# A decoder block's routing re-ordered, its expert loop nested, and the final normalisation moved into the loop's last step

## What was changed

1. Routing: the gate exponentials and placings of tiles 3 to 5 come together after the tile loop; the bias pieces move one tile earlier; the rank products alternate between two PSUM banks at the end; the table's columns are transposed before the gathered rows; the first low part is computed ahead of the table; the scatter of tile 5's entries comes behind the first gather.
2. All engines loop over 8 groups of 8 steps, and a group past the last step is skipped as a whole.
3. The last step (`more < 1`) fetches the 8 tiles before its own result is there, also gathers its own 128 rows (`redo[0]`), adds its result to them on chip, and gathers its tail's 32 rows (`redo[1]`) once the tail is added. All 10 pieces are normalised; the 8 tiles are stored, and then the two redone pieces are scattered over them.

```diff
+GROUP_STEPS = 8
+        def rank_bank(t):
+            return 2 if t in (NT - 4, NT - 2) else 7
+        redo = [place[3][:, 0:D], place[3][0:TAIL, D:2 * D]]
+        FINAL = [0, 1, NT] + list(range(2, NT)) + [NT + 1]
 # sync engine
-            with sp.Fori(0, MAXS) as j:
-                _, _, tail, before, more, _, e_next = load_step(sp, j)
+            with sp.Fori(0, MAXS // GROUP_STEPS) as group:
+                with sp.If(group * GROUP_STEPS < total):
+                    with sp.Fori(0, GROUP_STEPS) as nth:
+                        j = group * (GROUP_STEPS) + nth
+                        with sp.If(j < total):
+                            _, _, tail, before, more, _, e_next = load_step(sp, j)
...
+                            with sp.If(more < 1):
+                                wait_reg(sp, added, j * 16 + 32)
+                                wait_reg(sp, tadded, before * 16 + 16)
+                                wait_reg(sp, gsig_done, j * 2 + 2)
+                                wait_reg(sp, tup_mm, before + tail + 1)
+                                for t in range(NT):
+                                    sp.dma_start(fin[t], acc_t[t]).then_inc(rows_tile_in[t], 16)
+                                for t in range(NT):
+                                    sp.wait_ge(rows_tile_in[t], 32)
+                                sp.sem_inc(acc_read)
+                                for t in range(NT):
+                                    sp.wait_ge(fin_done, t + 1)
+                                    sp.dma_start(out_t[t], fin[t]).then_inc(stored, 16)
 # TensorE (its loop is nested in the same way)
-                if t >= 1:
+                if 1 <= t < NT - 4:
                     pe.wait_ge(rank_read, t)
+                if t > NT - 4:
+                    pe.wait_ge(rank_read, t - 1)
-            pe.wait_ge(rows_in, 16)
-            rows_turn()
             pe.wait_ge(columns_done, 1)
             for q in range(4):
                 last = tr(bank(0)[0:1, q * P:(q + 1) * P], tab_c[:, q:q + 1], ident[:])
             last.then_inc(columns_mm, 1)
+            pe.wait_ge(rows_in, 16)
+            rows_turn()
 # ScalarE
-                if t >= 3:
+                if 3 <= t < NT - 2:
                     gate_exp(t - 3)
             part_out(NT - 2)
+            for t in range(NT - 5, NT - 2):
+                gate_exp(t)
             h2T_out(NT - 1)
 # ... in the loop
                         output(0)
+                                with act.If(more < 1):
+                                    final_square(0)
                         output(1)
+                                with act.If(more < 1):
+                                    for n in range(1, len(FINAL)):
+                                        final_square(n)
 # GpSimd, last step
+                                    g.indirect_dma_start(out=redo[0], out_offset=None, in_=acc_rows, ...).then_inc(redo_in[0], 16)
...
+                                    pool.wait_ge(stored, 16 * NT)
+                                    for q, at in enumerate((meta[:, u, 0:1], redo_at[0:TAIL, 0, 0:1])):
+                                        pool.wait_ge(redo_done, q + 2)
+                                        g.indirect_dma_start(out=out[0], ..., in_=redo[q], ...).then_inc(redo_out, 16)
 # VectorE
-                if t >= 3:
+                if 3 <= t < NT - 2:
                     place_rows(t - 3)
-                if t >= 1:
-                    bias_part(t - 1)
+                if t < NT - 1:
+                    bias_part(t)
             top(NT - 2)
-            place_rows(NT - 3)
+            for t in range(NT - 5, NT - 2):
+                place_rows(t)
+            top(NT - 1)
...
+            low(0, 0)
             dve.wait_ge(columns_mm, 1)
 # ... in the loop
+                                with dve.If(more < 1):
+                                    final_scale(0)
+                                    dve.wait_ge(redo_in[0], 16)
+                                    wait_reg(dve, y_done, j * 2 + 3)
+                                    v.tensor_tensor(out=redo[0], in0=redo[0], in1=yrow[u], op=ALU.add).then_inc(redo_done, 1)
+                                    for n in range(1, len(FINAL)):
+                                        final_scale(n)
```

## The program it belongs to

```
x = x + mixer(rmsnorm(x), ...)            # attention + recurrent branch, then w_out
h = rmsnorm(x)                            # 1024 tokens x 1024
top_val, top_idx = top_k(h @ w_router + b_router, 4)   # 4 of 32 experts per token
gate = softmax(top_val)
# rows sorted by expert, in chunks of 128:
gu  = xc @ w_gate_up[e] + b_gate_up[e]
act = (clip(u) + 1) * (min(g, 7) * sigmoid(1.702 * g))
y   = act @ w_down[e] + b_down[e]
x   = x + sum over the 4 experts of gate * y
out = rmsnorm(x, norm_final_g)
```

## Where the time went without the edit

| what | us |
|---|---|
| median of 3 runs | 2077.68 (2076.31 to 2078.06) |
| profiled execution | 2074.86 |
| its span | 2073.3 |
| TensorE busy | 1973.8 (95%) |
| VectorE busy | 1569.1 (76%) |
| ScalarE busy | 1281.5 (62%) |
| mean granted clock of TensorE | 0.98 |

### Profiler output for the unedited kernel

One profiled execution on the slowest core, in us unless ns is written; L12 is line 12 of the kernel. 1 busy time (PEld: TensorE's weight loads), 2 busy tenths in 40 slices (PEclk: granted clock), 3 DMA queues, 4 the chain that ended last, 5 costly groups with the idle time before them and its releaser, 6 DMA issues.

```text
span 2073.3 us, 37336 instructions
## 1 busy us (share of the span) xinstructions
PE 1973.8 (95%) x11800; PEld 1531.8 (74%) x11801; DVE 1569.1 (76%) x2033; ACT 1281.5 (62%) x1765; POOL 298.3 (14%) x335
## 2 busy tenths in 40 slices
PE   7999899999995999999999999999999999999992
PEld 6777678888674777777777778777778878777781
DVE  4788756565665879788777779977869979877894
ACT  5555455454544667667666568756667767656773
POOL 3100000000135111102222111311111101221100
PEclk9999999999996999999999999999999999999996
DMA  5020111011545978989887799979889979888994
GB/s 181 21 102 1 41 42 41 21 41 41 198 160 155 312 256 300 365 291 371 283 276 265 263 357 373 322 261 368 295 286 373 378 285 370 289 290 288 377 331 171
DMA packets 255968, 489.52 MB, mean 236 GB/s; under 512 B 20011, under 2 KB 38279, under 8 KB 255824
## 3 DMA queue, kind: packets, MB, share of 16 engines
q1 hardware_dynamic: 233824, 439.56, 58.7%
q0 software_dynamic: 21056, 49.34, 9.0%
q10 hardware_dynamic: 1040, 0.00, 0.0%
HBM read 461.01 MB, written 32.05 MB: 238 GB/s over the span
## 4 chain that ended last, share of the span: by engine, by line
PE 88%; DVE 5%; issue 2%; ACT 2%; SPq 1%; DMA 1%; another core or an unknown queue 0%; DVEq 0%; ACTq 0%
PE psum L799 17%; PE psum L800 16%; PE psum L803 16%; PE psum L812 8%; PE psum L481 3%; PE psum L483 3%; PE psum L482 3%; PE psum L614 3%; PE psum L616 3%; PE psum L618 3%; PE psum L785 3%; PE psum L829 1%; PE psum L762 1%; PE psum L733 1%; PE psum L734 1%
## 5 line engine op out<-in xcount | busy, mean ns | idle before, releaser
L1833 DVE TENSOR_TENSOR w_lo<-ring,w_hi 128x1024 fp32r<-128x1024 f32 x768 | 910.4, 1221 | 98.0 <-ACT w_hi L1152 83.5
L1152 ACT ACTIVATE w_hi<-ring 128x1024 fp32r<-128x1024 f32 x768 | 789.8, 1057 | 136.4 <-PE psum L803 132.0
L799 PE MATMUL psum<-w_hi,rows_hi 128*128 128x512 f32 x1024 | 426.2, 416 | 0.0
L800 PE MATMUL psum<-w_hi,rows_lo 128*128 128x512 f32 x1024 | 400.5, 391 | 0.0
L803 PE MATMUL psum<-w_lo,rows_hi 128*128 128x512 f32 x1024 | 316.5, 390 | 0.0
L803 PEld LDWEIGHTS psum<-w_lo,rows_hi 128*128 128x128 f32 x1024 | 192.8, 188 | 41.3
L800 PEld LDWEIGHTS psum<-w_hi,rows_lo 128*128 128x128 f32 x1024 | 193.4, 189 | 38.4
L799 PEld LDWEIGHTS psum<-w_hi,rows_hi 128*128 128x128 f32 x1024 | 194.0, 189 | 37.4
L799 PE MATMUL psum<-w_hi,act_hi 128*128 128x512 f32 x512 | 215.8, 421 | 0.7 <-ACT w_hi L1152 0.7
L800 PE MATMUL psum<-w_hi,act_lo 128*128 128x512 f32 x512 | 199.9, 390 | 0.0
L812 PE MATMUL psum<-ring,region_m 128*32 128x256 f32 x3072 | 171.9, 379 | 0.0
(11 more groups left out here) (351 smaller groups left out, 3027.0 us busy)
## 6 DMA issues: line engine op xcount, KB each, us to landing
ring<-in_w_gate_up_dram SPq DMA_DIRECT2D x128, 2048.0 KB, 10.9
ring<-in_w_down_dram SPq DMA_DIRECT2D x64, 2048.0 KB, 12.7
ring<-in_w_in_dram SPq DMA_DIRECT2D x16, 512.0 KB, 5.2
region_m<-in_x_dram SPq DMA_DIRECT2D x8, 512.0 KB, 9.4
ring<-in_w_in_dram SPq DMA_DIRECT2D x2, 2048.0 KB, 15.7
ring<-in_w_out_dram SPq DMA_DIRECT2D x2, 2048.0 KB, 7.7
region_a<-in_x_dram POOLq DMA_DIRECT2D x8, 512.0 KB, 5.8
acc_rows<-region_a POOLq DMA_DIRECT2D x8, 512.0 KB, 3.2
```

The lines of the kernel that those rows point to most:

```text
L799: mm(bank(i), hi[:, ks], wh, start=False, stop=False)
L800: mm(bank(i), lo[:, ks], wh, start=False, stop=False)
L1152: act.activation(w_hi[:, n % NBUF, :], place[i][:, k0 * HALF:(k0 + 2) * HALF], ACT.Copy).then_inc(hi_done, 1)
L1833: v.tensor_tensor(out=w_lo[:, n % NBUF, :], in0=place[i][:, k0 * HALF:(k0 + 2) * HALF], in1=w_hi[:, n % NBUF, :].bitcast(f32), op=ALU.subt ...
```

## Measured

Run time went up by 0.92%.

The changed kernel takes 2096.36 us (median of 6 runs, 2094.66 to 2098.55), the kernel before 2077.83 us in the same comparison (6 runs). The ratio is 1.0092, 95% interval 1.0081 to 1.0103.

The account below looks back on a forecast made before the run. TensorE was taken to bound the expert loop, its matmuls unchanged; gains of 12.5 us at the end and 4 at the start, less 2 for loop cost, took 14.5 us off 2077.7, giving 2063 us, range 2055 to 2070.

Parts of the forecast that it names:

- cost of the loop: In the 32 expert steps: nested index, more branches and inner-loop ends, mostly hidden by TensorE's queue, cost 1 to 3 us.
- the start: Routing before the expert loop: an earlier table and a shorter VectorE chain gain 4 us, within 1 to 7.
- the end: After the last expert output at 2035.3 us: earlier fetch, kernel ending near 2060, a gain of 11 to 14 us.
- The slower way that I named: In the expert loop: larger bodies and nesting idle TensorE 1 us or more per step, about 2093 us; slower, chance 0.03.
- VectorE's chain: In routing: taking a bias piece off VectorE and freeing the rank banks shortens its chain by 1 to 2 us.
- The walk of the sync engine: After the last output: 32 nonexistent steps, one table load each, 33 intervals in 46.6 us; nesting skips them in eights.
- the price behind the last full tile: After the last full tile is scaled at about 2048: store 5 to 6 us, then two scatters 5 to 7 us.
- The passes ahead of it: After the last output: adding the last step's rows, about 1.3 us, then eight scaling passes at 1.39 us each.

## Review

### Why the prediction was wrong

I predicted 2063 us and a chance of 0.95 for faster; it was 2096.36 us, slower by 0.9%.

**The main cause was missing from the sum.** The change puts square roots into the body of ScalarE's expert loop, behind a branch that only the last step takes. With them the program loads a function table three times in every step, 96 loads of 1.28 us. With the squares and roots moved behind the loop and nothing else altered the kernel took 2077.02 us, 19.3 us less, and no load was left in the steps; with two such roots, behind the same kind of branch, added to the old kernel, it took 2097.49 us instead of 2078.43. I had read the branch as code that is skipped. What is skipped are the roots; the loads stand outside the branch and run each time.

The step of the prediction that failed is its cost of the loop, 1 to 3 us in 32 steps for a nested index and more branches, with nothing for table loads. Nesting and branches themselves measured 1.3 us over 30 steps (1285.05 against 1283.74), well within that. The missing 20.3 us came from ScalarE, busy 28.3 us of a 36.1 us step before and 31.6 of 37.5 after. ScalarE was under 80% busy before, yet the step grew by 1.4 us for 3.85 us of loads. The three loads stand within 10 us of each other early in the step. VectorE waits 3.5 us for ScalarE's high parts instead of 1.1, falls behind, and delivers the activation late in the step, where TensorE waits 0.9 and 0.3 us for it; before, it had no wait there. Steps of 36.1 us grew by 1.4, those of 39.5 by 0.8, those of 45.2 by 0.6, and those of 48.7 not at all.

The loads are not the whole miss, which is 33 us. Without them the kernel takes 2077.02 us, still 14 us above the forecast and no faster than before. The rest is in the start and the end, below.

The Trainium skill, "ScalarE: Activation LUTs", section "What ACT_TABLE_LOAD costs", gives 1283 ns for one load, and the trace agrees (1283 ns). The same section of the Trainium skill adds about 1.4 us of drain to every switch; here ScalarE stood idle 0.6 us in all ahead of the 32 loads at the sigmoid, and the next activation starts 0.01 us behind a load (1264.68 + 1.28 = 1265.96, next at 1265.97). The page and the trace differ, and the measurement decides. The same page of the Trainium skill, in "Table sets: the hidden batching unit", tells authors to group calls by table set, and says that copy is in every set. The loads here stand ahead of copies too, so a needed function is not the only thing that places one.

**The slower way that I named had the right time and the wrong mechanism.** I put 2093 us on nesting and longer bodies leaving TensorE idle 1 us or more in each step. The stretch did grow by about 1 us a step, but the nested kernel without the roots in its loop has steps as long as before. That the number came near is luck.

**The start was half right and worth nothing.** I counted 4 us for a table that no longer waits behind the row transposes, for one table load less, and for a shorter chain. From the last x2 to the loop's first matmul it gained 4.8 us, less 1.3 us for the bias piece that now stands in the tile loop's beginning. Moving that piece was to help shorten VectorE's chain by 1 to 2 us; it stands ahead of the second x2, which now comes 9.1 us behind the first instead of 6.6. What I missed is that the first step wants more than its table. With the squares and roots out of the loop, that step took 43.34 us with the new order and 36.96 with the old, and the whole kernel 2077.02 against 2073.07 us. With the old order, and only the table's transposes and one low part put first, the loop began 3.5 us earlier and the first step was 1.8 us longer, ScalarE waiting 5.3 us for gate and up weights. Two of these four loads are issued only when the first gathered rows are there, and in this kernel those come no earlier. I had asked what the table waits for and not what else the first step waits for. In the full new order GpSimd also gets to the loads and the gather of the second step later (the gather was issued at 707.9 us instead of 695.0), and TensorE waited for it at the end of the step, 4.12 us with the roots in the loop and 1.23 us without them. With the longer wait its granted clock fell to 0.50 between 714 and 722 us, which is part of the 47.45 us that this step took. What the late gather alone costs was not isolated.

**The end was right in kind, and smaller.** I expected 11 to 14 us; my own terms, ending at 2057.7 to 2060.7 us, give 12.6 to 15.6. From the last output to the end the kernel took 28.3 us instead of 38.7, a gain of 10.4, but the last step takes 3.4 us longer. Some 2 us of these are a square, its root and two table loads ahead of the second half of the output, which starts at 2068.61 us though its products end at 2066.64; the rest is as much as the steps of 36.1 us grew. With the squares behind the loop the gain at the end was 5.1 us and the last step as long as before, so squares and roots in the loop were worth 2 us net at the end. The walk of the sync engine over 32 steps that don't exist is gone, as forecast. The term that was wrong is the price behind the last full tile: I took the store for 5 to 6 us and the scatters for 5 to 7, 10 to 13 in all, and it was 13.7. The last store landed 2.7 us after the last full tile's scaling (2083.2 to 2085.9), behind it came 4 us of scatters, and then GpSimd's drain of 6.85 us, which I had not counted; that the sum came near is luck. That drain stood in the old kernel too, 6.53 us from 2049.7, under the final pass. The passes ahead of it, for which I had 12.4 us from the end of the last output, took 13.9. In the kernel with the old routing order and the squares behind the loop, leaving out the scatters and the wait ahead of them took the time from 2073.07 to 2063.16 us, with that drain under the final pass again.

### What to carry to other kernels

Before a function from another table set goes into a loop of ScalarE, even behind a branch that is hardly ever taken, price a table load for each iteration and look in the new trace for loads on that engine; a block that runs once belongs behind the loop. An engine that is not the bottleneck on average can still set a step's length where its work is bunched, and the wait can show up later and behind another engine. When a loop is made to start earlier, list everything that its first iteration waits for, here the weights and the gathered rows, since the last of them decides; and before giving work at the very end to another engine, look at how long its drain is and what has hidden it so far.

### What was not expected of the hardware

- A table load took 1283 ns in each of the 96 cases. The idle time of ScalarE ahead of the 64 loads at L1222 and L1230 is 1.2 us in all; ahead of the 32 at L1186 it is 17.8 us, 17.6 of them without a releaser in the trace.
- GpSimd's drain at the end of the program took 6.5 to 6.9 us in every kernel (6.53 before, 6.85 after, 6.69 without the last scatters), though its last DMA had been issued 13.5 us ahead of it before the change and 1.9 us after. TensorE's and the sync engine's took 0.01 us.
- TensorE's granted clock fell from 1.00 to 0.50 during its wait of 4.12 us at the end of the first step, and was back at 1.00 only after 720 us, though its work had begun again at 716.4. The wait of 1.23 us at the same place in the kernel with the squares behind the loop left it at 1.00.
- An outer loop with an inner one of eight steps costs about 0.5 us where a group ends, and nothing in the steps between (39.54 and 39.53 us for like steps before and after nesting).
